# V transposed once during the query and gate projection instead of per attention tile, and the attention's loop over tile pairs written as straight code

## The edit

In layer B's projection, every fourth output block of the four looped steps reads 128 columns of V from device memory on SP's queue (`read_turn`), transposes them on TensorE into bank 5 after the next block (`turn`), copies the bank out on ScalarE (`copy_turn`) and writes the rows to a new scratch `vt` (`write_turn`); the cached V of the sample stream is turned in the first step and the last 64 columns in the last one, so there are 18 such turns. The attention tiles load V already transposed, with four DMAs a tile, and `transpose_v` and both `read_v` are gone. To make room, `q2`, which holds the squared queries, goes from two buffers to one. `run_attention` has no loop any more: tiles 0 to 8 are straight code on every engine.

```diff
-                    b(f"{tag}_gap0", [P, 2048 - 3 * PT])
-                    m.q2, m.qacc = b(f"{tag}_q2", [P, 2, PT]), b(f"{tag}_qacc", [P, PT])
+                    m.v_in, m.v_out = b(f"{tag}_v_in", [P, P]), b(f"{tag}_v_out", [P, P])
+                    b(f"{tag}_gap0", [P, 744])
+                    m.qacc = b(f"{tag}_qacc", [P, PT])
+                    b(f"{tag}_gap1", [P, 344])
+                    m.q2 = b(f"{tag}_q2", [P, PT])
...
-                    if known(s, 1, PN):
+                    if known(s, 1, PN) and not (m.heads and not gate):
                         t = s - 1
-                        if m.heads and not gate:
-                            continue
                         if late(m, s, j):
...
                     if m.first_weights:
                         stage_store(eng, s, j)
                         stage_load(eng, s, j)
+                    else:
+                        read_turn(eng, s, j)
+                        write_turn(eng, s, j)
...
-                              .then_inc(m.q2_done, 1)
+                            need(eng, m.q2_added, NB * t + j)
+                            nc.scalar.activation(m.q2[:, :], m.q[:, j, :], ACT.Square).then_inc(m.q2_done, 1)
                     blk = input_place(s, j)
                     if blk is not None:
...
-                nc.vector.tensor_copy(m.qacc[:, :], m.q2[:, 0, :]).then_inc(m.q2_added, 1)
+                nc.vector.tensor_copy(m.qacc[:, :], m.q2[:, :]).then_inc(m.q2_added, 1)
             else:
                 eng.wait_ge(m.q2_added, NB * t + q)
-                nc.vector.tensor_tensor(m.qacc[:, :], m.qacc[:, :], m.q2[:, q % 2, :], ALU.add).then_inc(m.q2_added, 1)
+                nc.vector.tensor_tensor(m.qacc[:, :], m.qacc[:, :], m.q2[:, :], ALU.add).then_inc(m.q2_added, 1)
 
...
+        def turns(s, j, step):
+
+            if not isinstance(s, int):
+                return [j // 4] if j % 4 == step else []
+            if s == 1:
+                return [3] if j == 12 + step else []
+            return [0] if s == PN and j == step else []
+
+        def turned(s, i):
+
+            if isinstance(s, int):
+                return 0 if s == 1 else 4 * (PN - 2) + 1
+            return s * 4 + (i - 7)
+
+        def turn_width(s):
+
+            return SAMPLE if isinstance(s, int) and s == PN else P
+
+        def read_turn(eng, s, j):
+            for i in turns(s, j, 0):
+                n, width = turned(s, i), turn_width(s)
+                need(eng, b1.v_turned, n)
+                if isinstance(s, int) and s == 1:
+                    eng.wait_ge(r.k_stored, 16 * RN)
+                    eng.wait_ge(r.v_stored, 16 * RN)
+                    src = A["v0"]
+                elif isinstance(s, int):
+                    src = A["v"][:, TOTAL - width:TOTAL]
+                else:
+                    src = A["v"][:, cols(s * 512 + (i * P - 1024), width)]
+                eng.dma_start(b1.v_in[:, 0:width], src).then_inc(b1.v_read, 16)
+
+        def turn(eng, s, j):
+            for i in turns(s, j, 1):
+                n, width = turned(s, i), turn_width(s)
+                eng.wait_ge(b1.v_read, n * 16 + 16)
+                need(eng, b1.v_copied, n)
+                if isinstance(s, int) and s == 1:
+                    eng.wait_ge(r.kstd_done, RN)
+                nc.tensor.transpose(bank[5][0:width, 0:P], b1.v_in[:, 0:width], ident[:, :]).then_inc(b1.v_turned, 1)
+
+        def copy_turn(eng, s, j):
+            for i in turns(s, j, 2):
+                n, width = turned(s, i), turn_width(s)
+                eng.wait_ge(b1.v_turned, n + 1)
+                need(eng, b1.v_written, n * 16)
+                nc.scalar.activation(b1.v_out[0:width, :], bank[5][0:width, 0:P], ACT.Copy).then_inc(b1.v_copied, 1)
+
+        def write_turn(eng, s, j):
+            for i in turns(s, j, 3):
+                n, width = turned(s, i), turn_width(s)
+                eng.wait_ge(b1.v_copied, n + 1)
+                if isinstance(s, int):
+                    dst = A["vt"][0:P, :] if s == 1 else A["vt"][WINDOW + TOTAL - width:WINDOW + TOTAL, :]
+                else:
+                    dst = A["vt"][cols(s * 512 + (i * P - 1024 + WINDOW), width), :]
+                eng.dma_start(dst, b1.v_out[0:width, :]).then_inc(b1.v_written, 16)
+
         def attention_sync(eng):
+            def values_rows(s, par):
+
+                at = 0 if isinstance(s, int) and s == 0 else (s - 1) * AT + SAMPLE
+                if isinstance(s, int) and s == 0:
+                    eng.dma_start(m.v[0][:, 0, :], A["vt"][0:P, :]).then_inc(m.v_loaded[0], 16)
+                elif isinstance(s, int) and s == 1:
+                    new = at + WINDOW
+                    eng.dma_start(m.v[1][HEAD:P, 1, :], A["vt"][new:new + HEAD, :]).then_inc(m.v_loaded[1], 16)
+                    eng.dma_start(m.v[1][:, 2, :], A["vt"][new:new + P, :]).then_inc(m.v_loaded[1], 16)
+                    eng.dma_start(m.v[1][:, 3, :], A["vt"][new + HEAD:new + HEAD + P, :]).then_inc(m.v_loaded[1], 16)
+                else:
+                    for k in range(2):
+                        rows = A["vt"][cols(at + k * CHUNK, 2 * P), :].rearrange("(a p) d -> p a d", p=P)
+                        eng.dma_start(m.v[par][:, k:4:2, :], rows).then_inc(m.v_loaded[par], 16)
+
+            def last_rows(s, par):
+
+                at, n = (WINDOW, 1) if isinstance(s, int) and s == 0 else ((s - 1) * AT + (SAMPLE + WINDOW), 4)
+                rows = A["vt"][cols(at, n * CHUNK), :].rearrange("(a p) d -> p a d", p=CHUNK)
+                for e in range(2):
+                    eng.dma_start(m.v_last[par][e * HEAD:(e + 1) * HEAD, e, 0:n, :], rows).then_inc(m.v_loaded[par], 16)
...
-                    eng.dma_start(m.vt[0][:, 0:WINDOW], A["v0"]).then_inc(done, 16)
-                    eng.dma_start(m.vt[0][:, WINDOW:WINDOW + SAMPLE], A["v"][:, 0:SAMPLE]).then_inc(done, 16)
...
                     if part == 1:
-                        eng.dma_start(m.vt[par][:, w0:w0 + width], A["v"][:, cols(at - WINDOW + w0, width)])\
-                           .then_inc(done, 16)
+                        values_rows(s, par)
+                        if not first:
+                            last_rows(s, par)
...
+                eng.wait_ge(b1.v_written, 16 * (4 * (PN - 2) + 1))
                 tile(0, 0)
+                values_rows(0, 0)
                 tile(1, 1)
 
             def gate_sample():
-                eng.wait_ge(b1.proj_done, 2 * NB * (PN - 1) + NB - 1)
+                eng.wait_ge(b1.proj_done, 2 * NB * (PN - 1) + NB)
                 tile_gate(0, 0)
+                last_rows(0, 0)
+                last_rows(1, 1)
+
 
             def gate_first():
                 eng.wait_ge(b1.qms_done, PN)
+                eng.wait_ge(b1.v_written, 16 * (4 * (PN - 2) + 2))
                 tile_gate(1, 1)
...
-            for s in range(4):
+            for s in range(AN + 1):
                 body(s, s % 2)
-            with eng.Fori(0, (AN - 4) // 2) as i:
-                body(i * 2 + 4, 0)
-                body(i * 2 + 5, 1)
-            body(AN, 0)
...
-            def transpose_v(s, par):
-
-                before = unit_of(s, 0)
-                need(eng, m.pta_done, before)
-                need(eng, m.ptb_done, before)
-                loaded(eng, s, par)
-                if isinstance(s, int) and s == 0:
-                    eng.wait_ge(b1.std_done, PN)
-                if isinstance(s, int) and s == 1:
-                    eng.wait_ge(m.v_zero, 1)
-                pairs = 2 if isinstance(s, int) and s == 0 else 5
-                for k in range(min(pairs, 4)):
-                    nc.tensor.transpose(bank[4][:, k * P:(k + 1) * P], m.vt[par][:, k * CHUNK:k * CHUNK + P], ident[:, :])
-                k = pairs - 1
-                nc.tensor.transpose(bank[5][:, 0:P], m.vt[par][:, k * CHUNK:k * CHUNK + P], ident[:, :])
-                nc.tensor.transpose(bank[5][0:HEAD, P:2 * P], m.vt[par][:, pairs * CHUNK:(pairs + 1) * CHUNK], ident[:, :])\
-                  .then_inc(m.vt_done, 1)
-
...
-                eng.wait_ge(m.va_done, s + 1)
-                eng.wait_ge(m.vb_done, s + 1)
+                eng.wait_ge(m.v_loaded[par], s * 32 + 48)
+                if isinstance(s, int) and s < 2:
+                    eng.wait_ge(m.v_zero, (2, 6)[s])
...
-                if i == 0:
-                    transpose_v(s, par)
 
             def after_queries(s, j):
+                turn(eng, s, j)
                 if isinstance(s, int) and (s, j) == (1, 0):
...
-            def read_v(s, par):
-
-                pairs = 2 if isinstance(s, int) and s == 0 else 5
-                eng.wait_ge(m.vt_done, s + 1)
-                if isinstance(s, int) and s < 2:
-                    eng.wait_ge(m.v_last_zero, s + 1)
-                nc.vector.tensor_copy(m.v_last[par][HEAD:P, 1, pairs - 2, :], bank[5][HEAD:P, 0:P])
-                if pairs == 2:
```

(63 more changed lines are left out.)

## The program it belongs to

```python
def _sink_attention(q, k, v, sink, valid):
    s = jnp.einsum('bnqhgd,bnkhd->bnhgqk', q.astype(jnp.float32), k.astype(jnp.float32))
    s = s * (HEAD_DIM ** -0.5)
    s = jnp.where(valid[None, :, None, None, None, :], s, NEG)
    sk = sink.astype(jnp.float32).reshape(1, 1, N_KV, GROUP, 1, 1)
    m = jnp.maximum(jnp.max(s, axis=-1, keepdims=True), sk)
    p = jnp.exp(s - m)
    denom = jnp.sum(p, axis=-1, keepdims=True) + jnp.exp(sk - m)
    return jnp.einsum('bnhgqk,bnkhd->bnqhgd', p / denom, v.astype(jnp.float32))

def _layer_b(x, k_att, v_att, is_prompt, norm_g, w_in, q_norm, sink, w_out):
    u = _rmsnorm(x, norm_g) @ w_in
    q, gate = jnp.split(u, 2, axis=-1)
    q = _rmsnorm(q.reshape(bsz, t, N_HEADS, HEAD_DIM), q_norm)
    o = _band_attend(q, k_att, v_att, sink) if is_prompt else _step_attend(q, k_att, v_att, sink)
    y = (o * jax.nn.silu(gate.astype(jnp.float32))).astype(x.dtype) @ w_out
    return x + y
```

## The kernel as it stood

| what | value |
|---|---|
| time, median of 3 (lowest to highest) | 1520.12 us (1519.57 to 1522.78) |
| the profiled execution: time, span | 1520.08 us, 1518.3 us |
| PE busy | 1469.9 us (97%), 10668 matmuls |
| DVE, ACT, POOL busy | 1042.4 (69%), 709.0 (47%), 258.1 us (17%) |
| chain that ended last, by engine | PE 62%, DVE 5%, ACT 2%, issue 2%, DMA 1% |
| granted TensorE clock, mean | 0.993 |

### Profiler output for the unedited kernel

One profiled execution on the slowest core, in us unless ns is written; L12 is line 12 of the kernel. 1 busy time (PEld: TensorE's weight loads), 2 busy tenths in 40 slices (PEclk: granted clock), 3 DMA queues, 4 the chain that ended last, 5 costly groups with the idle time before them and its releaser, 6 DMA issues.

```text
span 1518.3 us, 31662 instructions
## 1 busy us (share of the span) xinstructions
PE 1469.9 (97%) x10668; PEld 1409.0 (93%) x10668; DVE 1042.4 (69%) x2254; ACT 709.0 (47%) x1584; POOL 258.1 (17%) x199
## 2 busy tenths in 40 slices
PE   7999999999999999999899999999988999999999
PEld 7999999999899999998899999999976788878888
DVE  7987866765698888888863453534377877767771
ACT  5432432336887777772352341433335444434440
POOL 0011111101344444341440000000001111111110
PEclk9999999999999999999999999999999999999999
DMA  6565655569855555556522202212264244423312
GB/s 238 169 211 198 219 178 202 198 225 334 280 169 171 153 168 163 160 164 209 161 62 81 96 30 91 77 52 92 64 196 130 80 111 121 121 80 102 96 50 77
DMA packets 202711, 219.35 MB, mean 144 GB/s; under 512 B 60496, under 2 KB 189264, under 8 KB 202576
## 3 DMA queue, kind: packets, MB, share of 16 engines
q1 hardware_dynamic: 190448, 208.27, 43.7%
q10 hardware_dynamic: 12128, 9.39, 1.9%
HBM read 132.56 MB, written 85.30 MB: 143 GB/s over the span
## 4 chain that ended last, share of the span: by engine, by line
PE 62%; DVE 5%; ACT 2%; issue 2%; DMA 1%; SPq 0%; ACTq 0%; POOL 0%; DVEq 0%
PE s_banks L791 22%; PE bank L1754 10%; PE bank L1465 10%; PE s_banks L1432 5%; PE s_banks L1687 3%; PE bank L1448 3%; PE bank L791 2%; PE bank L1702 2%; PE bank L1736 2%; ACT m_p L1950 2%; PE bank L1740 1%; DVE m_nmax L1808 1%; PE bank L1705 1%; DMA r_x<-xT_dram 1%; DMA x_dram<-r_x 1%
## 5 line engine op out<-in xcount | busy, mean ns | idle before, releaser
L1950 ACT ACTIVATE m_p<-s_banks,m_nm 128x192 f32<-128x192 f32 (+2 forms) x264 | 106.1, 414 | 185.8 <-DVE m_nm L1812 185.5
L1754 PE MATMUL bank<-m_y_hi,w_hi_a 128*128 128x256 f32 (+1 forms) x512 | 150.7, 294 | 2.8 <-DVE w_lo_a L911 2.1
L1754 PE MATMUL bank<-m_y_lo,w_hi_a 128*128 128x256 f32 (+1 forms) x512 | 145.6, 284 | 0.0
L1754 PE MATMUL bank<-m_y_hi,w_lo_a 128*128 128x256 f32 (+1 forms) x512 | 145.5, 284 | 0.0
L791 PE MATMUL bank<-a_hi,w_hi_a 128*128 128x352 f32 x384 | 123.7, 322 | 1.3 <-DVE a_out L691 1.1
L791 PE MATMUL bank<-a_hi,w_lo_a 128*128 128x352 f32 x384 | 124.0, 323 | 0.0
L791 PE MATMUL bank<-a_lo,w_hi_a 128*128 128x352 f32 x384 | 123.9, 323 | 0.0
L791 PE MATMUL s_banks<-b_hi,w_hi_b 128*128 128x352 f32 x336 | 110.8, 330 | 0.0
L1465 PE MATMUL bank<-r_y_hi,w_hi_a 128*128 128x264 f32 x384 | 109.3, 285 | 0.6 <-ACT r_std L1360 0.6
L1465 PE MATMUL bank<-r_y_lo,w_hi_a 128*128 128x264 f32 x384 | 109.1, 284 | 0.0
L1465 PE MATMUL bank<-r_y_hi,w_lo_a 128*128 128x264 f32 x384 | 108.9, 283 | 0.0
(11 more groups left out here) (224 smaller groups left out, 4624.3 us busy)
## 6 DMA issues: line engine op xcount, KB each, us to landing
w_raw_b<-weights_dram SPq DMA_DIRECT2D x26, 512.0 KB, 4.6
w_raw_a<-weights_dram SPq DMA_DIRECT2D x25, 512.0 KB, 4.6
sga_dram<-a_out SPq DMA_DIRECT2D x48, 176.0 KB, 2.9
r_xc_hi<-xc_hi_dram SPq DMA_DIRECT2D x32, 264.0 KB, 3.0
r_xc_lo<-xc_lo_dram SPq DMA_DIRECT2D x32, 264.0 KB, 3.3
r_xc<-xc_dram SPq DMA_DIRECT2D x32, 264.0 KB, 3.8
r_sg<-sga_dram SPq DMA_DIRECT2D x32, 264.0 KB, 3.6
r_x<-xT_dram SPq DMA_DIRECT2D x64, 132.0 KB, 2.1
```

What stands on the lines that cost most here:

```text
L1754: mm = nc.tensor.matmul(out_bank(ts, blk)[:, 0:width], w[pw][:, kt * P:(kt + 1) * P], (m.y_hi, m.y_lo)[px][tp][:, kt, 0:width], start=(n = ...
L1950: nc.scalar.activation(m.p[:, q, k, v0:192], s_banks[:, 2 * q + e, bp * 192 + v0:(bp + 1) * 192], ACT.Exp, bias=m.nm[:, q, k:k + 1], accum ...
```

## Measured

Change in run time: +0.89%.

The changed kernel takes 1533.93 us (median of 5, 1529.74 to 1538.31), against 1520.12 us before: slower, at a ratio of 1.0089 (95% interval 1.0065 to 1.0112). The profiled execution took 1533.93 us, with a span of 1532.2 us.

What follows compares the result with a forecast made beforehand. TensorE was taken to bound both the projection and the attention's steady part. 13.3 us removed, less 3.6 for transposes and 2.5 for waits, gave about 7 us faster, 1513 us, range 1504 to 1524.

Steps and rivals of the forecast that it cites:

- the allowance for TensorE's waits in the projection: Layer B's projection: where stores lag, TensorE waits inside a full stage; 2.5 us allowed in all.
- a read only behind that block's stores: Projection: the queue issues each read behind its block's stores, and the turn stands one block later, about 3.9 us.
- The rival that was named: Projection: gate-block reads land late, about nine turns wait 1.9 us each, 17 us in all, about 1527 us; slower had chance 0.15.
- One buffer of squared queries: Projection: the single buffer should hide in the slack of VectorE and ScalarE; no separate cost was given.
- The turns themselves: Projection: 18 single transposes added, estimated at 0.2 us each with the switch around them, 3.6 us.
- The loop: Attention loop's second pass: straight code removes 1.64 us of issue wait and 4.35 us in the first unit, 6.0 us.
- V's transposes in the attention: Attention tile starts: removing V's transposes and the wait for its copies saves about 1.04 us a tile, 7.3 us.
- tiles 0 and 1 add little: Attention's start: the saving from V's transposes was counted for tiles 2 to 8 only, with little from the first two.

## Afterwards

### Why the prediction was wrong: the reads of V stood behind long lists on an in-order queue

**What was forecast, and what came.** About 7 us faster was forecast, 1513 us with a range up to 1524. The kernel became slower, 1533.93 us against 1520.12. The forecast took 13.3 us off the attention and put 6.1 us on the projection (3.6 for the transposes, 2.5 for waits). Measured, the attention (from the first to the last scores) became 24.2 us shorter and the projection (from its first matmul to the first scores) 36.1 us longer. The attention's gain was 10.9 us larger than forecast, which by luck hid a part of the projection's miss of 30.0 us.

**The main cause.** The step that failed is the allowance for TensorE's waits in the projection: 2.5 us. TensorE's waits for V's reads were 22.4 us by the trace, 9.1 and 7.2 of them at two turns alone, and with what follows a wait (the half clock) the late reads cost 29.5 us. This is shown by two runs. With the reads of the first and the last turn alone issued ahead of the lists that they stood behind, the kernel took 1513.33 us, and its projection was 21.8 us shorter than in the changed kernel. With all 18 reads issued at the head of their block it took 1503.29 us, the projection was 7.7 us shorter still, and no turn waited for a read.

**How it comes about.** SyncE issues its DMAs in program order, one about every 0.6 us in such lists. The last turn's read stood behind the loads of the first attention tiles and was issued 9.9 us after that list began, when TensorE already stood at the transpose. The first turn's read stood behind ten stores of the states, from 797.7 to 804.0 us, and three stores of its block, and was issued at 805.66 us. In the looped steps two things count: a gate's store stands ahead of the read and waits for ScalarE's output, and the three stores of a block then take 1.9 us to issue (873.82 to 875.76 us at the first such place). No run separates the two. The forecast had the right fact, "a read only behind that block's stores", but gave no price to the two blocks with a list in them, which the kernel's code shows (`store_states` at block 12 of the first step, `start` at block 0 of the last). The Trainium skill, page "DMA: Bandwidth & Descriptors", section "Issuing engines are not separate DMA queues", calls the sequencer's time to initiate a DMA "usually small relative to the DMA itself". Here one issue (0.6 us) is small beside the landing of a read (2.0 us in the median of the 17 of 64 KB), but ten in a row (6.3 us) are not, and the measurement decides. The section "Rules for kernel authors" of that page advises to issue a DMA early and wait for it late; the run with all reads early agrees, at 30.6 us less than the changed kernel.

**The rival that was named.** The prediction named late reads as the strongest way to the slower side, at about 1527 us, with nine turns of the gate blocks waiting 1.9 us each. The mechanism came true, but the size was held by two turns of 7.2 and 9.1 us, and the longer of them is not in a gate block. In the looped steps four turns waited, one in each step, 6.1 us in all (22.4 less the two long waits): at the first of them, after block 13, the read was issued at 875.76 us, behind a gate's store and two stores of queries, and the transpose waited 1.70 us for it.

**The clock.** In the stretches with the long waits the granted clock is 0.90 and 0.93, between the two levels of 2.4 and 1.2 GHz. After the 9.1 us of waiting the matmuls start 0.30 us apart, and from 1102.8 us on 0.16 us apart again. After the 7.2 us they start 0.29 us apart until 816.1 us. Against 0.16 us for each, this adds about 2.0 us to the one wait and 2.6 us to the other. The Trainium skill, page "TensorE: Matmul & The Clock Gate", section "HAM oscillation — how this bites in real kernels", describes waits for DMA that let the clock fall to half; the trace agrees.

**One buffer of squared queries.** It was forecast to hide in the slack of VectorE and ScalarE. It does in the looped steps, but not in the first one. There ScalarE and GpSimd still split weights, and VectorE steps that run beside a split on GpSimd take long: 2.72 us at 774.69 us in the changed kernel, against 0.52 us for the same step at 780.16 us. That these steps make the wait is read from the trace and was not tested by itself. With the single buffer alone changed in the kernel before, TensorE waits 4.0 us for the sum of the squares, and the projection is 4.6 us longer (1523.77 us).

**The turns themselves.** Forecast 3.6 us for 18. What is left of the projection's growth is 36.1 less 21.8, 7.7 and 4.6, or 2.0 us, 0.1 us for each. The trace agrees: with all reads early, 0.43 us pass from the last matmul before a turn to the second one behind it, where two steps of 0.16 us would do, so 0.11 us more. The 0.2 us of the forecast rested on no row and was too high.

**The loop.** Forecast 6.0 us from the pass between its two iterations. With the loop written out alone the kernel took 1512.51 us, and the three units around that pass 6.5 us less: this step held. The other 2.1 us of straight code come from elsewhere (below). The Trainium skill, page "Runtime: NRT & Kernel Launch", section "Instruction fetch mechanics", holds that a taken branch to code outside the window of instructions forces a fetch before execution goes on; the waits for issue at that pass, 1.64 and 1.55 us, and their absence in straight code agree, though no run here shows the fetch itself.

**V's transposes in the attention.** Forecast 7.3 us, for tiles 2 to 8, at 1.04 us each. The changed kernel is 15.6 us faster from first to last scores than the one with straight code alone. Over the steady tiles, from the 21st unit to the last, the difference is 6.0 us. Five tiles begin there, and with straight code alone the two units at such a start take about 0.8 us more than two others (6.08 and 5.55 us at tile 4, against 5.42), 4.0 us in all; the other 2.0 us are a faster cadence of the matmuls (below). In the kernel before, the two units at the start of tile 5 took 6.17 and 6.00 us against 5.51, 1.15 us more (the 6.00 us that the forecast gave to the first unit is that of the second). Part of this was a wait for ScalarE's copies of V, 2.7 us in five places before and 0.7 us in one place with straight code alone. So against straight code the price of 1.04 us a tile was too high.

The other 9.6 us lie in the first 20 units, with the starts of tiles 0 to 3, and the step "tiles 0 and 1 add little" missed there: the unit in which tile 1 begins alone took 12.54 us with straight code and 7.52 us in the changed kernel. TensorE's waits for ScalarE's copy of the probabilities with straight code alone, ahead of V's transposes (L1716) and ahead of the values (L1732), and in the changed kernel (L1797):

```profile
PE bank L1716 <- ACT m_pt_a L1957: 6.6, 3, 4.1
PE bank L1732 <- ACT m_pt_a L1957: 5.8, 4, 2.2
...
PE bank L1797 <- ACT m_pt_a L2002: 7.0, 5, 2.1
```

They fall from 12.4 to 7.0 us, which is 5.4 of the 9.6 us. A part of the rest is the clock: from 1100 to 1150 and from 1150 to 1200 us the granted clock is 0.97 and 0.93 with straight code alone, and 1.00 and 0.97 in the kernel with all reads early, whose attention is as long as the changed kernel's. The 9.6 us were not taken apart by a run.

### What to carry to other kernels

When a producer's DMA is put into an existing queue, list what stands ahead of it in each block, in the first and the last above all, where stores of results and loads of the next stage gather; count about 0.6 us for an issue as the trace shows it, add what the queue itself waits for, and compare with the time until the consumer needs the data. A transfer that a full, in-order engine waits for belongs at the head of the list, and its place is worth more than its size: here 18 reads of at most 64 KB in the wrong place took 29.5 us, and moving the issue turned a loss of 0.89% into a gain of 1.03%. A kernel's stages with a hidden chain (the start of the attention) repay a look at their own waits, not a price carried over from the steady state.

### What the runs showed of the hardware that was not expected

The matmuls of the output projection come in two cadences, with the same operation, shape and granted clock: about 0.118 us from start to start in most tiles before (a unit of 5.51 us) and about 0.113 us in the changed kernel (5.42 us). In the kernel before, only the units from 1400 to 1433 us had the shorter one. With the loop written out alone, the cadence changes from tile to tile. It makes about 1.5 us of the 8.6 us by which the attention became shorter there; another 0.9 us lies where tiles 4, 5 and 7 begin. No run here isolates what sets the cadence, so the cause stays open. So does that of the 2.1 us by which layer B's projection starts later in the changed kernel. With all reads early it starts 1.3 us later than before, with the two end reads early 1.8 us later; with the loop alone written out, or the single buffer of squared queries alone, it starts 0.4 and 0.7 us earlier.
